# First weight load, tile-0 products, normalisation order and final scaling re-ordered in an 8-core hybrid decoder

**Trace summary.** The page is one execution under the profiler, slowest core; times in us unless marked ns, Lnnn a source line. Parts: engine busy times, 40 slices in busy tenths (PEclk is TensorE's granted clock), DMA queues, the critical chain, the costliest instruction groups (busy, mean ns, idle before and its releaser), DMA issues.

```text
span 3316.5 us, 45013 instructions; the slowest of 8 cores (3309.9 to 3316.5 us)
## 1 busy us (share of the span) xinstructions
PE 3223.8 (97%) x15581; PEld 1503.7 (45%) x15581; DVE 1778.9 (54%) x2589; ACT 981.6 (30%) x1541; POOL 497.5 (15%) x548
## 2 busy tenths in 40 slices
PE   7999999999999999999998899999999999999998
PEld 3444444444443344444455344444444444444443
DVE  5856644544447854444576754444776574444445
ACT  3423323311133331113327621113422232311123
POOL 1122112200023320002221310002111211400010
PEclk8999999999999999999986899999999999999999
DMA  9987988112126722212213121212869889512122
GB/s 179 186 146 133 166 137 140 35 26 51 26 51 103 131 37 36 51 26 39 39 26 64 35 43 26 51 33 44 140 118 166 134 140 153 92 32 45 26 39 102
DMA packets 80041, 269.38 MB, mean 81 GB/s; under 512 B 4688, under 2 KB 6864, under 8 KB 79824
## 3 DMA queue, kind: packets, MB, share of 16 engines
q0 software_dynamic: 68704, 247.49, 44.1%
q1 hardware_dynamic: 11120, 19.01, 1.9%
HBM read 505.57 MB, written 8.39 MB: 155 GB/s over the span
## 4 chain that ended last, share of the span: by engine, by line
PE 91%; DVE 4%; DMA 2%; issue 1%; ACT 1%; POOL 0%; DVEq 0%; ACTq 0%; POOLq 0%; SPq 0%
PE bank L372 27%; PE bank L358 26%; PE bank L433 10%; PE bank L423 9%; PE bank L453 9%; PE bank L548 3%; PE bank L517 1%; PE bank L442 1%; DMA a_uT<-a_w_s 1%; PE bank L594 1%; DVE hTp L886 1%; PE bank L561 1%; PE bank L562 1%; DMA ring<-a_w_out 1%; PE bank L570 0%
## 5 line engine op out<-in xcount | busy, mean ns | idle before, releaser
L372 PE MATMUL bank<-m_aT,ring 128*128 128x512 bf16 x4096 | 894.5, 379 | 0.0
L893 DVE TENSOR_TENSOR xT<-bank,xT 128x512 f32<-128x512 f32 x640 | 434.7, 689 | 668.1 <-PE bank L372 459.8
L662 ACT ACTIVATE m_aT<-m_rl 128x512 bf16<-128x512 f32 x512 | 320.6, 629 | 1060.0 <-DVE m_rl L926 1060.0
L926 DVE SCALAR_TENSOR_TENSOR m_rl<-bank,m_rs 128x512 f32<-128x512 f32 x512 | 351.4, 691 | 515.4 <-PE bank L358 477.8
L372 PEld LDWEIGHTS bank<-m_aT,ring 128*128 128x128 bf16 x4096 | 400.6, 98 | 483.4
L358 PE MATMUL bank<-m_hT,ring 128*128 128x512 bf16 x2048 | 448.6, 380 | 2.2 <-DVE xT L893 2.2
L358 PE MATMUL bank<-hTp,ring 128*128 128x512 bf16 x2048 | 447.2, 379 | 0.0
L433 PE MATMUL bank<-hTp,ring 128*128 128x512 bf16 x1536 | 358.3, 379 | 0.0
L423 PE MATMUL bank<-ring,hTp 128*128 128x512 bf16 x1536 | 340.3, 384 | 10.0 <-DMA ring<-a_w_in 7.5
L453 PE MATMUL bank<-a_uT,ring 128*128 128x512 bf16 x1536 | 334.1, 379 | 1.1 <-DMA ring<-a_w_out 1.0
L358 PEld LDWEIGHTS bank<-m_hT,ring 128*128 128x128 bf16 x2048 | 200.7, 98 | 245.4 <-issue 5.1
(11 more groups left out here) (117 smaller groups left out, 2090.0 us busy)
## 6 DMA issues: line engine op xcount, KB each, us to landing
ring<-a_w_in POOLq DMA_DIRECT2D x96, 1024.0 KB, 14.9
ring<-m_w POOLq DMA_DIRECT2D x64, 1024.0 KB, 10.4
ring<-a_w_out POOLq DMA_DIRECT2D x64, 768.0 KB, 8.0
ring<-b_w_in POOLq DMA_DIRECT2D x8, 1024.0 KB, 12.2
ring<-b_w_out POOLq DMA_DIRECT2D x8, 1024.0 KB, 11.6
out<-xT SPq DMA_DIRECT2D x16, 512.0 KB, 2.9
xT<-x SPq DMA_DIRECT2D x6, 1024.0 KB, 64.0
ring<-c_w_in POOLq DMA_DIRECT2D x4, 1024.0 KB, 9.6
```

The source lines that it names most:

```text
L372: mm = pe.e.matmul(bk[:], lhsT=w_slot(use, 4)[:, fc % 4, dc * 128:(dc + 1) * 128], rhs=m_aT[i % 2][:, fc, :], start=(fc == 0), stop=(fc == 7))
L662: act.e.activation(out=m_aT[i % 2][:, fc, :], in_=m_rl[fc % 2][:], func=AF.Square).then_inc(*up("hidden", ("aT", l, i, fc)))
L893: dve.e.tensor_tensor(out=xs(dc, tt), in0=bank(use)[:], in1=xs(dc, tt), op=ALU.add).then_inc(*up("x_sum", ("x", dc, tt, v), ("drained", use)))
L926: dve.e.scalar_tensor_tensor(out=m_rl[fc % 2][:], in0=bank(("w1", l, i, fc))[:], scalar=0.0, in1=m_rstd[tt], op0=ALU.max, op1=ALU.mult).th ...
```

**Timings so far.**

| | before |
|---|---|
| time, median of 3 runs | 3317.47 us (3316.51 to 3544.17) |
| profiled execution: its own time | 3317.78 us |
| span of its slowest core | 3316.5 us |
| spans of all 8 cores | 3309.9 to 3316.5 us |
| PE busy | 3223.8 us (97%) |
| DVE, ACT, POOL busy | 1778.9, 981.6, 497.5 us |
| share of PE in the chain that ended last | 91% |

**Reference program.**

```python
def mixer_a(h, w_in, b_in, vn_g, vn_b, w_s, b_s, w_out):      # layers 0 and 3
    z = gelu(h @ w_in + b_in); u, v = split(z, 2)             # 3072 each
    v = layernorm(v, vn_g, vn_b)                              # chunks of 128 positions, 8 groups
    gate = einsum('gts,bcsgd->bctgd', tril(w_s), v) + b_s
    return (u * gate) @ w_out
def mixer_c(h, w_in, w_dw, b_dw, ln_g, ln_b, w_out):          # layer 2
    a, g = split(h @ w_in, 2); y = a * sigmoid(g)
    y = causal_depthwise_conv(y, w_dw, 31 taps) + b_dw
    return silu(layernorm(y, ln_g, ln_b)) @ w_out
for i in range(4):
    x = x + mixer[i % 3](rmsnorm(x, norm_mix[i]), ...)        # 0: A, 1: B, 2: C, 3: A
    x = x + square(relu(rmsnorm(x, norm_mlp[i]) @ w1[i])) @ w2[i]
return rmsnorm(x, norm_final)
```

**Change tried.** In layer 0 the first weight block is issued once half of the first x tile is there, and the second once all of it is. The squares of that tile are shared between ACT and DVE, and ACT executes one Ln on a constant before them. The first four v products are computed together, the outer loop over the eight chunks of h. The spatial weights `a_w_s` are laid out by the host so that each partition's part is contiguous, and are loaded once x tile 0 is there. x tiles 1, 2 and 3 are loaded later; squares, sum and norm of tile 1 move to earlier u groups, and POOL's sum of them to behind the last u weight of tile 0. In layer 2 ACT executes an Ln on a constant before the last squares, DVE makes the last shifted copies, the mean is squared on ACT from its bank, and the variance and the mean's copy come from the banks on DVE. At the end the norm of tile 2 is computed within the last w2 product, its scaling is done on DVE after the last two additions of tile 3, and tile 3 is stored in eight pieces instead of four.

```diff
-    din("a_w_s", (2, 8, 128, 128))
+    din("a_w_s", (2, 128, 8 * 128))
...
+    warm = sb("warm", (128, 1), F32)
...
+    first_sq = {}
+    last_cm = {}
...
         for dc in range(KC):
+            if l == 3 and i == 15 and dc == 4:
+                pe_stat(pe, ("f", 3, 2))
             bk = pe_take(pe, ("w2", l, i, dc))
...
         if l == 3:
-            pe_stat(pe, ("f", 3, 2))
             pe_stat(pe, ("f", 3, 3))
...
                 pe.e.matmul(bk[:], lhsT=onesm[0:1, :], rhs=a_bvr[:, vp * 512:(vp + 1) * 512], start=True, stop=True).then_inc(*up("banks", ("bv", l, vp)))
+        def first_v():
+            bks = [pe_take(pe, ("v", 0, 0, 0, c)) for c in range(4)]
+            pe.wait_ge(("w", "wv", 0, 0, 0))
+            w = w_slot(("wv", 0, 0, 0), 8)
+            for kc in range(KC):
+                pe.wait_ge(("h", 0, 0, kc))
+                for c in range(4):
+                    mm = pe.e.matmul(bks[c][:], lhsT=hTp[0][:, kc, c * 128:(c + 1) * 128], rhs=w[:, kc, :], start=(kc == 0), stop=(kc == 7))
+                    if kc == 7:
+                        mm.then_inc(*up("banks", ("v", 0, 0, 0, c), *([("w_used", ("wv", 0, 0, 0))] if c == 3 else [])))
...
                             *up("banks", ("rs", l, half)))
+                if (l, tt, vp) == (0, 0, 0):
+                    first_v()
+                    continue
                 for c in range(4):
...
                 u_group(tt, cj)
-                if l == 0 and tt == 0 and cj == 19:
+                if l == 0 and tt == 0 and cj == 12:
                     pe_stat_sum(pe, ("n", l, 1))
...
         if l == 0:
-            act_norm(act, ("n", l, 0), 0, 0)
+            act.e.activation(out=warm[:], in_=epst[:], func=AF.Ln).then_inc(*up("log", ("warm0",)))
+            for kc in range(KC):
+                i, old = sq_ring.take((("n", 0, 0), kc))
+                first_sq[kc] = (i, old)
+                if kc % 2 == 0:
+                    act.wait_ge(("sq_taken", *old) if old is not None else None)
+                    act.wait_ge(("x", kc, 0, 0))
+                    act.e.activation(out=sqb[i][:], in_=xs(kc, 0), func=AF.Square).then_inc(*up("squares", ("sq", ("n", 0, 0), kc)))
+            act_norm_inv(act, ("n", 0, 0))
         for vp in range(6):
...
                 u_group(tt, cj)
-                if l == 0 and tt == 0 and cj == 10:
+                if l == 0 and tt == 0 and cj == 2:
                     act_squares(act, ("n", l, 1), 1, 0)
-                if l == 0 and tt == 0 and cj == 19:
+                if l == 0 and tt == 0 and cj == 12:
                     act_norm_inv(act, ("n", l, 1))
...
                 i, old = sq_ring.take(((n, tt), dc))
+                if n == "cm" and dc == 7 and tt < 2:
+                    last_cm[tt] = (i, old)
+                    continue
                 act.wait_ge(("sq_taken", *old))
-                act.wait_ge(("acc", dc))
+                act.wait_ge(("acc_low" if tt < 2 else "acc", dc))
                 act.e.activation(out=sqb[i][:], in_=c_acc(dc, tt), func=func, bias=pv[:, bd + dc:bd + dc + 1], scale=1.0).then_inc(
...
+        def mean_square(tt):
+            act.wait_ge(("cm", tt))
+            act.wait_ge(("yT", 3, 7))
+            act.e.activation(out=c_rs[tt], in_=bank(("cm", tt))[:], func=AF.Square).then_inc(*up("mean_sq", ("mean_sq", tt)))
         def moments(tt):
...
             act.wait_ge(("cm", tt))
-            act.wait_ge(("cent", tt - 2, 7) if tt > 1 else ("sd_used", ("n", l, 3)))
+            act.wait_ge(("cent", tt - 2, 7))
             act.e.activation(out=c_mean[tt % 2][:], in_=bank(("cm", tt))[:], func=AF.Copy).then_inc(*up("mean", ("drained", ("cm", tt))))
             act.wait_ge(("cq", tt))
-            act.wait_ge(("nr", tt - 2, 7) if tt > 1 else ("yT", 3, 7))
+            act.wait_ge(("nr", tt - 2, 7))
             act.e.activation(out=c_rs[tt % 2], in_=bank(("cq", tt))[:], func=AF.Copy).then_inc(*up("mean", ("mean", tt), ("drained", ("cq", tt))))
...
                 stat(1, dc - 1)
-        for tt in range(2):
-            stat(tt, 7)
-            moments(tt)
+        act.e.activation(out=warm[:], in_=epst[:], func=AF.Ln).then_inc(*up("log", ("warm",)))
+        stat(0, 7)
+        stat(1, 7)
+        mean_square(0)
+        mean_square(1)
         ln_inv(0)
...
         if l < 3:
-            if tt < 2:
-                dve_norm(dve, ("n", l + 1, tt), l + 1, tt, xv(l, 3), hTp[tt], ("w1", l, 14 + tt, 7))
+            dve_norm(dve, ("n", l + 1, tt), l + 1, tt, xv(l, 3), hTp[tt], ("w1", l, 14 + tt, 7))
             return
+        for kc in range(KC):
+            dve_final(dve, tt, kc)
+    def dve_final(dve, tt, kc):
         k = ("f", 3, tt)
-        sd = sdb[slot(sd_ring, k)]
         g = PCOLS["norm_final"]
         dve.wait_ge(("inv", k))
-        for kc in range(KC):
-            dve.wait_ge(("x", kc, tt, xv(3, 3)))
-            keys = [("y", kc, tt)] + ([("sd_used", k)] if kc == 7 else [])
-            dve.e.scalar_tensor_tensor(out=xs(kc, tt), in0=xs(kc, tt), scalar=pv[:, g + kc:g + kc + 1], in1=sd[:], op0=ALU.mult, op1=ALU.mult).then_inc(
-                *up("scaled", *keys))
+        dve.wait_ge(("x", kc, tt, xv(3, 3)))
+        keys = [("y", kc, tt)] + ([("sd_used", k)] if kc == 7 else [])
+        dve.e.scalar_tensor_tensor(out=xs(kc, tt), in0=xs(kc, tt), scalar=pv[:, g + kc:g + kc + 1], in1=sdb[slot(sd_ring, k)][:], op0=ALU.mult, op1=ALU.mult).then_inc(
+            *up("scaled", *keys))
...
                 dve_add(dve, ("w2", l, i, dc), dc, tt, xv(l, q))
-        dve_after(dve, l, 2)
-        dve_after(dve, l, 3)
+                if l == 3 and i == 15 and dc > 5:
+                    for kc in range(4):
+                        dve_final(dve, 2, 4 * dc - 24 + kc)
+        if l == 3:
+            dve_after(dve, l, 3)
...
         if l == 0:
+            for kc in range(1, KC, 2):
+                i, old = first_sq[kc]
+                dve.wait_ge(("sq_taken", *old) if old is not None else None)
+                dve.wait_ge(("x", kc, 0, 0))
+                dve.e.tensor_tensor(out=sqb[i][:], in0=xs(kc, 0), in1=xs(kc, 0), op=ALU.mult).then_inc(*up("first_sq", ("sq", ("n", 0, 0), kc)))
             dve_norm(dve, ("n", l, 0), l, 0, v0, hTp[0], None)
...
                 s_group(tt, cj)
-                if l == 0 and tt == 0 and cj == 14:
+                if l == 0 and tt == 0 and cj == 5:
                     dve_norm(dve, ("n", l, 1), l, 1, v0, hTp[1], None)
...
             dve.wait_ge(("cT", dc, 3))
-            dve.e.transpose(out=c_low[:, :, dc, :], in_=c_cT[dc % 2][:, 0:1024]).then_inc(*up("acc"))
+            dve.e.transpose(out=c_low[:, :, dc, :], in_=c_cT[dc % 2][:, 0:1024]).then_inc(*up("acc", ("acc_low", dc)))
+            if dc == 7:
+                dve.wait_ge(("acc_low", 7))
+                for tt in range(2):
+                    dve.wait_ge(("sq_taken", *last_cm[tt][1]))
+                    dve.e.tensor_scalar(out=sqb[last_cm[tt][0]][:], in0=c_acc(7, tt), scalar1=pv[:, bd + 7:bd + 8], scalar2=None, op0=ALU.add).then_inc(
+                        *up("shifted", ("sq", ("cm", tt), 7)))
             dve.e.transpose(out=c_up[:, dc, :, :].rearrange("p t s -> p (t s)"), in_=c_cT[dc % 2][:, 1024:2048]).then_inc(*up("acc", ("acc", dc)))
+        def ln_head01(tt):
+            dve.wait_ge(("cq", tt))
+            dve.wait_ge(("mean_sq", tt))
+            dve.e.tensor_tensor(out=c_rs[tt], in0=bank(("cq", tt))[:], in1=c_rs[tt], op=ALU.subtract).then_inc(*up("var", ("var", tt), ("drained", ("cq", tt))))
+            dve.wait_ge(("sd_used", ("n", l, 3)))
+            dve.e.tensor_copy(out=c_mean[tt][:], in_=bank(("cm", tt))[:]).then_inc(*up("var", ("mean", tt), ("drained", ("cm", tt))))
...
         for tt in range(NT):
-            if tt in (0, 2):
-                ln_head(tt)
-                ln_head(tt + 1)
+            if tt == 0:
+                ln_head01(0)
+                ln_head01(1)
+            if tt == 2:
+                ln_head(2)
+                ln_head(3)
             for dc in range(KC):
...
             for vp in range(6):
+                if l == 0 and tt == 0 and vp < 2:
+                    pool.wait_ge(("x", 1 if vp == 0 else 7, 0, 0))
                 load(pool, ("wv", l, tt, vp), w_in[6 + vp])
...
                     sum_squares(pool, ("n", l, (vp + 1) // 2))
-                if (l, tt, vp) == (0, 1, 1):
-                    sum_squares(pool, ("n", l, 1))
...
         pool.e.dma_start(out=a_bvr, in_=dram["a_b_in"][ia:ia + 1, AW:2 * AW], max_dma_last_dim=8192).then_inc(*up("bv_in%d" % ia, ("bvr", l), by=16))
-        if l == 0:
-            pool.wait_ge(("x", 1, 0, 0))
-            pool.wait_ge(("x", 5, 0, 0))
         v_part(0)
...
                 load(pool, ("wu", l, tt, q), w_in[q])
+                if (l, tt, q) == (0, 0, 5):
+                    sum_squares(pool, ("n", l, 1))
             if tt + 1 < NT:
...
             ia = l // 3
-            sp.wait_ge(before(2, True) if l else ("inv", ("n", 0, 0)))
```

(25 more changed lines are left out.)

**Effect.** Faster: a run takes 0.63% less time than it did.

| | before | changed |
|---|---|---|
| time, median | 3316.60 us (lowest 3316.19) | 3296.89 us (lowest 3295.02) |
| ratio | | 0.9937, 95% interval 0.9925 to 0.9950 |
| span of the slowest core, profiled execution | 3316.5 us | 3295.3 us |
| PE busy | 3223.8 us | 3217.3 us |

The kernel became about 20 us faster, 0.6%. Runs in which one die had a lower granted clock are left out of all comparisons here; where only two undisturbed times of a kernel remain, both are given.

What follows compares the result with a forecast made beforehand. The prediction took the kernel as bound by TensorE nearly everywhere (PE busy 97%). Opening gains of 17 less 4 left 13; 13 + 3.5 after the convolution + 5 at the end made 21.5 us, so 3296 us, range 3287 to 3309.

Steps and rivals of the forecast that it cites:

- The spatial weights: Opening of layer 0: PE's 5.72 us wait for the spatial weights goes, plus 2 us of slow clock: 5.7 + 2 us.
- The first weight: Opening: of PE's 7.52 us wait, 3.5 us come back, as five blocks no longer share the first weight's transfer.
- The norm of tile 1: Opening: norm moved to an earlier group where DVE has slack; 4.3 us gate wait plus 2 us slow clock back.
- The charge of 4 us for the late tile 1: Opening: x tile 1 asked for some 14 us later, ACT probably waits for it; 4 us taken back for PE.
- After the convolution: PE's 7.67 us wait for the layer norm's chain loses a table load, two copies, part of last squares: 3.5 us.
- The end: Norm and scaling of tile 2 no longer stand between the last product and tile 3's scaling: about 5 us.
- The strongest rival of the forecast: Opening: tile 1 lands 66 us after issue, ACT stands 40 us, PE loses 30 more: about 3328 us; no separate chance.

**Why the prediction was right in its time, and where its terms were off.**

The kernel went from 3316.6 to 3296.9 us; 3296 was forecast. The main cause is the opening of layer 0, which gives about 15 of the 21 us that the middle of the eight cores gains up to its end, and in it the end of PE's 5.7 us wait for the spatial weights: with the contiguous layout of these weights and the later loads of x in the old kernel, the first u product of tile 0 starts 8.7 us earlier. On the mean of the eight cores the opening divides like this:

| | forecast | measured |
|---|---|---|
| start of the first v product | 3.5 us | 1.5 us |
| from there to the first u product (spatial weights) | 5.7 + 2 us | 8.6 us |
| from there to the first MLP product (norm of tile 1) | 4.3 + 2 us | 4.7 us |
| charge for the later x tile 1 | -4 us | no wait of PE |
| opening | 13 us | 14.8 us |

The three gains of the forecast make 17.5, which it rounded to 17.

**The spatial weights (forecast 5.7 + 2 us).** The size was right, the mechanism incomplete. In the changed kernel the wait of 5.7 us is gone, the eight transposes behind it are 0.9 us shorter, and the 64 products behind them 2.1 us. But the forecast took the gain from the removal of PE's wait alone. With the new layout alone the load fell from 35.8 to 12.7 us, the wait vanished, and the kernel was not faster (3317.1 and 3321.8 us beside 3317.8 to 3321.3): PE waited for weight blocks instead, 11.7 us on the mean of the cores where it had waited 3.9. The DMA engines are full in this stretch. The short pieces of the old load had held back the x tiles in the same queue, and so left the weights 3.11 MB in 20 us; with the long pieces x moved up and they got 2.23 on the core with the least. The gain came only with a second relief. The later loads of x are one: with them and the layout in the old kernel the weights got 2.81 MB in the same 20 us, and u started 8.7 us earlier. The first block asked for ahead of the others, together with the earlier issue of the spatial weights, seems to be another: with x early but these in place, u starts only 1.3 us later than in the changed kernel, and two executions of the same opening differ by as much (1.4 us). What of that second relief belongs to which of its parts was not tried.

The Trainium skill, in "DMA: Bandwidth & Descriptors", section "Queues, rings and completion order", says that each DMA engine goes round the queues that have work and switches at packet bounds. The trace agrees: 804 packets of weights beside 810 of SP's queue in those 20 us, with 3.11 and 0.41 MB.

**The first weight (forecast 3.5 us): too high.** The forecast read PE's wait of 7.52 us on the slowest core. On four of the eight cores of the kernel before the first product waited last not for its weight but for DVE's scaling of tile 0, as on core 0 (PE's waits from 18 to 200 us):

```profile
PE bank L423 <- DVE hTp L886: 5.9, 1, 5.9
```

So the first product moved by 2.8 us between the slowest cores (23.30 to 20.52 us), but by 1.5 us on the mean of the eight. With five blocks issued together in the changed kernel, u starts 3.2 us later; but the first product then comes at 23.9 us, 1.8 later than in the kernel before, so the 3.2 us are no gain over that kernel. Why it comes later there is not shown; the spatial weights are then loaded earlier, beside the blocks. The first block is asked for when the first quarter of x tile 0 is there (two of its eight chunks), not the half. Sharing the squares did not bring the norm forward: the scaling of tile 0 by DVE begins at 16.06 us in the changed kernel's slowest core and at 16.13 in that of the kernel before. ACT's last square begins 0.65 us earlier (12.60 us, straight after the last piece of x), but the last two squares now end together and PE's two sums of them take 1.01 us, where one of 0.5 us was left before.

**The norm of tile 1 (forecast 4.3 + 2 us).** With the norm put back, the stage from u to the MLP is 5.2 us longer and the 4.3 us wait for a gate is back; from the kernel before to the changed one the stage lost 4.7 us. So the term was about 1.5 us too high, and it is the slow clock that was overrated. PE still stands idle twice before the v products of tile 1, for 0.51 and 1.36 us, and the granted clock falls to 0.50 of full speed behind it in both kernels; the 192 products became only 0.9 us shorter, not 2 (the kernel before, then the changed one):

```profile
131.22 44.16 PE L423 MATMUL bank<-ring,hTp 128*128 128x512 bf16 x192 [1.30 <-DVE a_gt L1003]
...
115.87 43.29 PE L442 MATMUL bank<-ring,hTp 128*128 128x512 bf16 x192 [1.36 <-DVE a_gt L1044]
```

**The charge of 4 us for the late tile 1: wrong.** The step that failed was to take the old landing times, 44 to 66 us, for the new load. In the kernel before the two halves of tile 1 landed 43.7 and 57.8 us after their issue, because x stood behind the spatial weights in SP's queue, which landed after 35.8 and 41.8 us: with the new layout alone the halves landed after 24.7 and 40.2. The times near 66 us belong to tiles 2 and 3, which stand behind other x tiles: they are just as long, 63.0 and 66.5 us for tile 3, when x is loaded early in the changed kernel. In the changed kernel the queue is clear and the halves land in at most 36.7 us; ACT waits 1.97 us, and PE not at all. The forecast took the price of the transfer from the very state that the change removes.

**After the convolution (forecast 3.5 us).** 3.1 us measured, and 3.1 in the old kernel with this part added. PE's wait itself hardly shrank (7.67 to 7.07 us on the cores shown): the squares and sums before it became quicker, so the wait began earlier. The last of these sums ends 6.0 us after the last convolution product, where it ended 8.7 us after it on those cores.

The Trainium skill, in "ScalarE: Activation LUTs", section "What ACT_TABLE_LOAD costs", gives about 1283 ns for one load of a table, and with a drain of about 1380 ns 2.66 us for every switch. The trace has 1.28 us for the load that now stands before the last squares, but no drain: in this kernel every next activation starts 11 to 13 ns behind the load, and the load can start 17 ns behind the activation before it.

**The end (forecast 5 us).** 3.1 us measured for the middle of the cores, 2.4 on their mean, and about 3 lost with the old end put back. The forecast's term came: from the end of the last MLP product to the scaling of tile 3 it now takes 5.3 us instead of 10.7 on the mean of the cores. But the sums for tile 2, 2.72 us of PE, were not removed, they stand before the last 32 products, and the last product comes 2.7 us later for them (from the module's last product 1399.9 us, 1397.1 before, means of the cores). The forecast counted the gross gain behind the last product and left this out. The eight smaller stores gave nothing that can be seen: from the last scaling to the end it takes 4.9 us, and 4.5 before.

So 3296 was met in part by luck, because errors cancelled: the gains of the opening came out 2.7 us below the forecast's 17.5, the charge of 4 us did not come, and the end gave 1.9 to 2.6 us less than forecast.

The strongest rival of the forecast, that ACT stands 40 us for tile 1 and the time is 3328 us, did not come: the wait was 1.97 us.

**What to carry to other kernels.**

Where the DMA engines are full, a wait for one load can't be priced by itself: ask which bytes will move up when that load becomes short, and whom they will displace. A layout with long rows should come with a look at what is queued behind it. And a landing time read from a crowded queue, here 44 to 66 us, is no price for a load that will be issued into an empty one, here at most 36.7 us.

**What the runs showed of the hardware that was not expected.**

While both had work, two queues shared the DMA engines by packets, not by bytes: 804 to 810 packets in 20 us, but 3.11 to 0.41 MB. A transfer in short pieces therefore protects its rivals: its own 0.5 MB took 35.8 us, and made the x tiles behind it wait, while the weights ran at seven eighths of the bytes. PE's clock fell after short waits too: behind 0.51 and 1.36 us of standing idle the granted clock was at 0.50 of full speed, as it was behind 4.32 and 1.30 us, and the 192 products that followed were only 0.9 us shorter.
